# Eight-core fused layer pair: a new order of the programs of all engines up to the first attention pair

### What is the reference?

```python
# first block: x (1024 x 1024), ctx (256 x 1024), c and c_ctx (1024)
shift, scale, gate = split(silu(c) @ w_ada + b_ada)          # also for c_ctx
h  = rmsnorm(x, norm_g) * (1 + scale) + shift
hc = rmsnorm(ctx, norm_g) * (1 + scale_c) + shift_c
q, k, v, za, u, bg, cg, zc = split(h @ w_in)                 # kc, vc from hc
...                                                          # attention, gated convolution, w_out
# second block, its memory part: mem is 256 x 1024, w_kv is 1024 x 2048
k, v = split(rmsnorm(mem, g_mem_kv) @ w_kv)
...                                                          # causal mixers, memory attention, MLP, final norm
```

### What was edited?

The loads come in another order: the table of constants ahead of everything wide, rows of x between tiles of w_kv, and the context ahead of the fourth block of w_ada. The low part of the memory's first half gets a room of its own. ScalarE splits weights ahead of squaring x. VectorE's eight steps put `x_low(k)` ahead of `modulation(k + 2)` and `x_scaled(k + 2)`, and take the context's norm in between. The context's sum goes to bank 4, where the turned modulation also lies. One low part (tile 15) goes from GpSimd to VectorE.

```diff
--- before.py
+++ after.py
@@ -81,7 +81,7 @@
           "qw2": 199616, "mkv": 208480}
 
 
-FIRST = {"m_raw": 131136, "m_hi": 139328, "cond": 147520, "csig": 147584, "cond32": 147648, "acc0b": 149056,
+FIRST = {"m_raw": 131136, "m_hi": 139328, "cond": 147520, "csig": 147584, "cond32": 147648, "acc0b": 149056, "m_lo": 153152,
          "squares": 157248, "ada": 173632, "mrow": 198208, "mem_rstd": 200256, "ctx_rstd": 201280, "vkraw": 202304}
 
 
@@ -247,7 +247,8 @@
         junk2 = room("rows", BANK)
 
 
-        m_raw, m_lo = blocks(first_room("m_raw", KT * C), KT), blocks(first_room("m_raw", KT * C, R), KT)
+        m_raw = blocks(first_room("m_raw", KT * C), KT)
+        m_lo = [blocks(first_room("m_lo", 4 * C, R), 4), blocks(first_room("m_raw", 4 * C, R, at=4 * C), 4)]
         m_hi = blocks(first_room("m_hi", KT * C, R), KT)
         cond, csig = blocks(first_room("cond", 2 * KT), KT), blocks(first_room("csig", 2 * KT), KT)
         cond32 = blocks(first_room("cond32", 32 * KT), KT)
@@ -426,6 +427,10 @@
 
             return 4 * n + 2 * mem_part(n)[a] + 2
 
+        def stat_bank(name):
+
+            return bank(5, 0, C) if name == "mem" else bank(4, C, 2 * C)
+
         def turned_block(j):
 
             return bank(4, 4 * j, 4 * j + 4)
@@ -436,6 +441,7 @@
         def _(sp):
             sp.dma_start(vec[:, :], small).then_inc(S["small_in"], 16)
             sp.dma_start(cond, cond_t).then_inc(S["small_in"], 16)
+            sp.dma_start(con[:, :], consts[:, 0:C_COLS]).then_inc(S["tables_in"], 16)
             sp.dma_start(m_raw[:, 0:4, :], mem_t[:, 0:4, :]).then_inc(S["wide_in0"], 16)
 
             def tile_load(idx):
@@ -464,29 +470,28 @@
 
             mem_load(0)
             sp.dma_start(m_raw[:, 4:8, :], mem_t[:, 4:8, :]).then_inc(S["wide_in1"], 16)
-            mem_load(1)
-            sp.dma_start(con[:, :], consts[:, 0:C_COLS]).then_inc(S["tables_in"], 16)
-            for t in range(2, MEM_SLOTS):
+            for t in range(1, MEM_SLOTS):
                 mem_load(t)
             x_load(0)
             x_load(1)
             mem_load(8)
             mem_load(9)
             x_load(2)
+            mem_load(10)
             x_load(3)
-            for t in range(10, 14):
-                mem_load(t)
-            tile_load(0)
+            mem_load(11)
+            mem_load(12)
             ada_load(0)
+            mem_load(13)
             mem_load(14)
             mem_load(15)
+            ada_load(1)
+            tile_load(0)
+            ada_load(2)
             tile_load(1)
-            ada_load(1)
-            ada_load(2)
-            ada_load(3)
-            ada_load(4)
             sp.dma_start(ctxF[:, :, :], ctx_t).then_inc(S["rows_in"], 16)
-            ada_load(5)
+            for j in range(3, 6):
+                ada_load(j)
             tile_load(2)
             ada_load(6)
             ada_load(7)
@@ -612,11 +617,9 @@
                 nc.gpsimd.tensor_tensor(act_lo[:, mem_slot(t), :], act_lo_f[:, mem_slot(t), :],
                                         act_hi[:, mem_slot(t), :].bitcast(F), ALU.subtract).then_inc(S["mem_low_odd"], 1)
 
-            for t in range(1, 12, 2):
+            for t in range(1, 14, 2):
                 mem_low(t)
             split(0, 0, free=False)
-            mem_low(13)
-            mem_low(15)
             split(0, 1, free=False)
 
             for i in range(0, 4):
@@ -676,7 +679,7 @@
             def stat_rms(name):
 
                 act.wait_ge(S["ss_ready"], NORM[name] + 1)
-                nc.scalar.activation(stat_rstd[STAT[name]], bank(5, 0, C), ACT.Sqrt, bias=eps[:, 0:1], scale=1.0 / D
+                nc.scalar.activation(stat_rstd[STAT[name]], stat_bank(name), ACT.Sqrt, bias=eps[:, 0:1], scale=1.0 / D
                                      ).then_inc(S["rms_ready"], 1)
 
             def mem_high(k):
@@ -726,48 +729,56 @@
             for k in range(4):
                 mem_high(k)
             mem_weight(0)
-            stat_squares("mem", 0, m_raw)
             act.wait_ge(S["wide_in1"], 16)
             for k in range(4, KT):
                 mem_high(k)
             stat_squares("mem", 1, m_raw)
             mem_weight(1)
+            stat_squares("mem", 0, m_raw)
             mem_weight(2)
             stat_rms("mem")
             for t in range(3, MEM_SLOTS):
                 mem_weight(t)
             x0_square(0)
             x0_square(1)
-            mem_values(0)
+            mem_weight(8)
+            mem_weight(9)
             x0_square(2)
             x0_square(3)
-            mem_weight(8)
-            mem_weight(9)
+            mem_values(0)
+            mem_weight(10)
+            x0_square(4)
+            x0_square(5)
+            mem_weight(11)
             mem_values(1)
-            for k in range(4, KT):
-                x0_square(k)
-            mem_weight(10)
-            mem_weight(11)
+            x0_square(6)
+            x0_square(7)
+            mem_weight(12)
             norm_rms("x0")
-            mem_weight(12)
             mem_weight(13)
+            mem_weight(14)
             mem_values(2)
             ada_row(0)
-            mem_weight(14)
             mem_weight(15)
             ada_row(1)
             x0_high(0)
             mem_values(3)
             ada_row(2)
             x0_high(1)
+            ada_row(3)
             act.wait_ge(S["rows_in"], 16)
             for h in range(2):
                 stat_squares("ctx", h, ctxF)
-            for k in range(2, KT):
-                if k + 1 < KT:
-                    ada_row(k + 1)
-                x0_high(k)
+            x0_high(2)
+            ada_row(4)
+            x0_high(3)
+            ada_row(5)
             stat_rms("ctx")
+            x0_high(4)
+            ada_row(6)
+            x0_high(5)
+            ada_row(7)
+            x0_high(6)
 
             def ctx_gained(k):
 
@@ -775,7 +786,10 @@
                 nc.scalar.activation(ctxF[:, k, :], ctxF[:, k, :], ACT.Identity, bias=ada_shift(k, 1),
                                      scale=ada_gain(k, 1)).then_inc(S["ctx_scaled"], 1)
 
-            for k in range(KT):
+            for k in range(4):
+                ctx_gained(k)
+            x0_high(7)
+            for k in range(4, KT):
                 ctx_gained(k)
             for a in range(2):
                 act.wait_ge(S["ctx_scaled"], 13 + 4 * a)
@@ -1401,8 +1415,9 @@
             def mem_low_rows(k):
 
                 dve.wait_ge(S["hi_ready"], k + 1)
-                dve.wait_ge(S["stat_sq"], k // 4 + 1)
-                nc.vector.scalar_tensor_tensor(out=m_lo[:, k, :], in0=m_raw[:, k, :], scalar=vec_gain(V_MEMKV, k),
+                if k >= 4:
+                    dve.wait_ge(S["stat_sq"], 1)
+                nc.vector.scalar_tensor_tensor(out=m_lo[k // 4][:, k % 4, :], in0=m_raw[:, k, :], scalar=vec_gain(V_MEMKV, k),
                                                in1=m_hi[:, k, :].bitcast(F), op0=ALU.mult, op1=ALU.subtract
                                                ).then_inc(S["lo_ready"], 1)
 
@@ -1478,8 +1493,8 @@
             stat_inverse("mem")
             mem_keys_out(0)
             mem_low(4)
+            mem_values_out(0)
             mem_low(6)
-            mem_values_out(0)
             x0_add(0)
             x0_add(1)
             mem_keys_out(1)
@@ -1487,44 +1502,44 @@
             x0_add(2)
             x0_add(3)
             mem_values_out(1)
+            mem_low(10)
             for k in range(4, KT):
                 x0_add(k)
-            mem_low(10)
+            mem_low(12)
+            norm_rstd("x0")
             mem_keys_out(2)
-            norm_rstd("x0")
-            mem_low(12)
+            mem_low(14)
             mem_values_out(2)
-            mem_low(14)
+            mem_low(15)
             modulation(0)
-            mem_values_out(3)
             dve.wait_ge(S["rstd_spread"], 1)
             x_scaled(0)
+            mem_values_out(3)
+            modulation(1)
+            x_scaled(1)
             mem_keys_out(3)
-            modulation(1)
-            x_low(0)
-            x_scaled(1)
-            modulation(2)
-            x_low(1)
-            x_scaled(2)
-            stat_sum("ctx")
-            for k in range(3, KT):
-                modulation(k)
-                x_low(k - 1)
-                x_scaled(k)
-            x_low(KT - 1)
+
+            def ctx_normed(a):
+
+                h = slice(4 * a, 4 * a + 4)
+                nc.vector.tensor_tensor(ctxF[:, h, :], ctxF[:, h, :], stat_wide("ctx", 4), ALU.mult
+                                        ).then_inc(S["ctx_scaled"], 8 if a else 1)
+
+            for k in range(KT):
+                x_low(k)
+                if k + 2 < KT:
+                    modulation(k + 2)
+                    x_scaled(k + 2)
+                if k == 1:
+                    stat_sum("ctx")
+                if k == 4:
+                    stat_inverse("ctx")
+                if k in (5, 6):
+                    ctx_normed(k - 5)
```

(43 more changed lines are left out.)

### Where does the old version spend its time?

How to read it: one execution, slowest core, us unless ns; L and a number is a source line. 1 busy time by engine, 2 the same in 40 slices (tenths; PEclk the granted TensorE clock), 3 DMA queues, 4 the chain that set the end, 5 groups by cost and what they waited for, 6 DMA issues and landing times.

```text
span 1200.4 us, 14651 instructions; the slowest of 8 cores (1190.8 to 1200.4 us)
## 1 busy us (share of the span) xinstructions
PE 1135.6 (95%) x5960; PEld 948.2 (79%) x5960; DVE 695.6 (58%) x928; ACT 526.8 (44%) x736; POOL 214.0 (18%) x115
## 2 busy tenths in 40 slices
PE   5887899899999999999999998899999999999998
PEld 4875688788888888888887786687778777777886
DVE  5634387835764395528667432845450434798976
ACT  5423334333544244423445112255343435788763
POOL 2330151213312241223221332000000111000000
PEclk9898899999999999999999998899999999999889
DMA  8934442222402230142212352012130217997992
GB/s 274 331 109 144 156 111 92 98 105 70 127 19 106 88 109 18 37 158 73 72 32 90 130 208 108 1 37 105 35 124 1 105 59 250 341 336 238 335 345 92
DMA packets 31490, 158.16 MB, mean 132 GB/s; under 512 B 5048, under 2 KB 5176, under 8 KB 19392
## 3 DMA queue, kind: packets, MB, share of 16 engines
q1 hardware_dynamic: 25520, 130.36, 32.0%
q10 hardware_dynamic: 5904, 26.87, 7.0%
HBM read 147.75 MB, written 4.23 MB: 127 GB/s over the span
## 4 chain that ended last, share of the span: by engine, by line
PE 81%; DVE 11%; ACT 3%; issue 2%; DMA 2%; SPq 0%; another core or an unknown queue 0%; POOL 0%; ACTq 0%; DVEq 0%
PE ps L2243 10%; PE ps L2245 9%; PE ps L2244 9%; PE ps L2886 4%; PE ps L2891 4%; PE ps L2881 4%; PE ps L2258 4%; PE ps L2260 3%; PE ps L2262 3%; PE ps L2575 3%; PE ps L2552 3%; PE ps L2642 2%; PE ps L2644 2%; PE ps L2643 2%; PE ps L2799 2%
## 5 line engine op out<-in xcount | busy, mean ns | idle before, releaser
L2243 PE MATMUL ps<-act_hi,w_hi 128*128 128x512 f32 x480 | 190.7, 397 | 1.3 <-DVE vct L1609 0.6
L2245 PE MATMUL ps<-act_hi,w_lo 128*128 128x512 f32 x480 | 187.8, 391 | 0.0
L2244 PE MATMUL ps<-act_lo,w_hi 128*128 128x512 f32 x480 | 187.0, 390 | 0.0
L598 POOL CAST w_hi<-raw 128x1024 fp32r<-128x1024 f32 x39 | 42.3, 1085 | 407.8 <-PE ps L2245 158.8
L2245 PEld LDWEIGHTS ps<-act_hi,w_lo 128*128 128x128 f32 x480 | 90.0, 188 | 20.4
L2243 PEld LDWEIGHTS ps<-act_hi,w_hi 128*128 128x128 f32 x480 | 90.1, 188 | 18.3 <-DVE vct L1609 1.8
L2244 PEld LDWEIGHTS ps<-act_lo,w_hi 128*128 128x128 f32 x480 | 90.2, 188 | 16.1
L600 POOL TENSOR_TENSOR w_lo<-raw,w_hi 128x1024 fp32r<-128x1024 f32 x39 | 99.3, 2546 | 3.1
L902 ACT ACTIVATE pt_hi<-ps 128x640 fp32r<-128x640 f32 (+1 forms) x64 | 43.5, 679 | 127.5 <-PE ps L2552 127.5
L1716 DVE TENSOR_TENSOR pt_lo<-ps,pt_hi 128x640 fp32r<-128x640 f32 (+1 forms) x64 | 50.5, 789 | 78.2 <-ACT pt_hi L902 78.1
L2258 PE MATMUL ps<-act_hi,w_hi 128*128 128x512 f32 x128 | 53.7, 420 | 10.3 <-DVE act_lo L1466 10.3
(11 more groups left out here) (454 smaller groups left out, 2624.0 us busy)
## 6 DMA issues: line engine op xcount, KB each, us to landing
act<-in_own_halves_dram SPq DMA_DIRECT2D x54, 1024.0 KB, 8.0
raw<-in_w_stream_dram SPq DMA_DIRECT2D x40, 512.0 KB, 3.7
act_lo_f<-in_w_mem_dram SPq DMA_DIRECT2D x16, 512.0 KB, 10.8
ada<-in_w_ada_dram SPq DMA_DIRECT2D x8, 1024.0 KB, 10.1
res<-in_x_t_dram SPq DMA_DIRECT2D x4, 1024.0 KB, 15.3
res<-in_w_gate_dram SPq DMA_DIRECT2D x8, 512.0 KB, 4.3
rope_sb<-in_rope_dram ACTq DMA_DIRECT2D x4, 1024.0 KB, 4.7
stage<-in_x_t_dram ACTq DMA_DIRECT2D x8, 512.0 KB, 4.2
```

What stands on the lines that cost most here:

```text
L2243: nc.tensor.matmul(out, wh, xh, start=start, stop=False, skip_group_check=onto)
L2244: nc.tensor.matmul(out, wh, xl, start=False, stop=False, skip_group_check=onto)
L2245: return nc.tensor.matmul(out, wl, xh, start=False, stop=stop, skip_group_check=onto)
```

### What were the times without the change?

| | us |
|---|---|
| median of 3 runs | 1204.91 (1201.75 to 1206.24) |
| the profiled execution's own time | 1202.17 |
| its span on the slowest core (core 4) | 1200.4 |
| TensorE busy, whole span | 1135.6 (95%) |
| VectorE, ScalarE, GpSimd busy | 695.6, 526.8, 214.0 |

### Faster or slower?

Change in run time: +0.96%.

| | before | after |
|---|---|---|
| median, us | 1204.1 (1201.75 to 1206.24, 4 runs) | 1214.93 (1213.3 to 1219.23, 4 runs) |
| slowest core of the profiled execution, us | 1200.4 (core 4) | 1211.9 (core 7) |

The ratio is 1.0096, with a 95% interval of 1.0062 to 1.013.

A forecast was written before the change was run, and what follows sets the result against it. TensorE was taken to bound the kernel, held up in the first 147 us by chains through in-order ScalarE and VectorE. Savings of 0.5 + 8 + 11 + 3 = 22.5 us gave 1183 us, range 1173 to 1195.

The forecast's parts named there:

- The end: After the changed stages: nothing later depends on absolute time, so the whole 22.5 us saving reaches the kernel's end.
- The eight steps: TensorE's waits for x_low and a copy, plus half-clock stretches, 17.6 us in all: 11 us taken back.
- the way to the other side: Context's sum and normalising on VectorE and ScalarE's square root stall several steps over 2 us; half clock; 1208 us; slower 0.03.
- The start and the memory stage: Constants land earlier, 0.5 us saved; weights split ahead of squares of x remove most TensorE waits and slow clock, 8 us.
- the slow clock: Memory stage: after the 3.11 us gap the clock falls to half until about 65 us, some 4 us lost.
- The evacuation: Behind the eight steps: ScalarE comes free earlier, the 3.2 us wait goes, 3 us saved.

### Why was the prediction wrong?

The forecast was 1183 us, from terms that add up to 22.5 us saved (which gives 1182.4); measured were 1214.93, slower by 10.8.

**The main cause** is one exchange in VectorE's list. In seven of the eight steps VectorE now runs `x_scaled(k + 2)` (1.28 us), and in some steps a part of the context's norm, before `x_low(k + 1)`, the low part of the 128 rows of x that TensorE is waiting for. TensorE's waits for `x_low` went from 8.7 to 19.7 us in the mean of the cores. With that exchange undone in the changed kernel, and all else left, they fell to 10.1 us, and the time from the first matmul of the steps to the attention pair fell from 63.8 to 50.6 us (66.5 to 53.2 where both ran on the same chip); on that chip, on four cores of each kernel with granted clocks equal to within 0.005, the whole kernel went from 1215.8 to 1205.5 us. With the exchange alone put into the kernel before, the stretch went from 53.0 to 60.4 us, and the cores with a mean granted clock of 0.97 or more from 1185.0 to 1196.0.

At equal clock the exchange costs about 10 us and turns a gain into a loss: on one chip the median core at a clock of 0.93 to 0.945 took 1210.4 us before, 1215.3 with the change and 1204.8 with the change but `x_low` first. About 5 us of the measured 10.8 go with a lower clock on two cores, taken up under "The end".

**The eight steps: forecast 11 us saved, measured 10.9 us lost**, with the 3.2 us saved at their end already counted in (14.1 without). This is the step that failed. The prediction put the wait for `x_low` down to its place behind the next modulation, and took the new order, `x_low(k)` ahead of `modulation(k + 2)`, as taking most of it away. That is the pair of the same line and not the pair that meets in time. When the turned modulation k + 2 arrives, `x_low(k)` is long done; what TensorE wants next is `x_low(k + 1)`, which the old list had behind `modulation(k + 2)` and the new one has behind `x_scaled(k + 2)` as well. The prediction compared VectorE's 3.1 us a step with TensorE's 4.4, which says that the work fits, and not what it stands behind. The plain wait of a step is 1.96 us where it was 0.77. The sum of the loss, from the timelines: 11.0 us more waits for `x_low`; 4.3 more of 16 groups of six matmuls at half clock, each 1.22 us longer (in the kernel before 97.53 to 100.25, 2.72 us, at half clock, and 105.08 to 106.58, 1.50 us, at full), 5.2 us; less 1.8 us (mean of the cores, 2.3 on the slowest) for a copy that no longer stands behind the context's load, and less the 3.2 us of the evacuation. That is 11.2 us, where 10.9 were measured.

The Trainium skill, page "PSUM — Partial Sum Buffer", section "Engine vs sequencer instructions", says that the queues of ScalarE, VectorE and GpSimd are strictly first in, first out. The trace agrees: on core 7 VectorE sat idle 27.5 us in waits for the turned modulation and never took the `x_low` behind it, not even where its input was done at 92.24 us and VectorE stood idle for 5.73 us until 100.30; that `x_low` began at 101.89.

So there is an order that neither kernel has: `x_low(k + 1)` ahead of `modulation(k + 2)` itself. On that core four of the seven `x_low` had their input before VectorE fell idle (one by 0.02 us), and then stood behind an idle time of 3.0 to 5.7 us. In the kernel before (core 3) an `x_low` had its input at 105.43 us (104.28 plus 1.15) and began at 106.94. No run tried this order.

**The clock** multiplied it. After the waits of 4.28, 3.75 and 4.10 us TensorE's matmuls ran at half clock (1.05 us for a pair, against 0.62); after the waits of 1.96 us they did in one step (1.05) and not in another (0.62). The granted clock of 100 to 125 us fell from 0.95 to 0.86 in the mean of the cores. The prediction had this as the way to the other side, with a chance of 0.03: context's norm in the chain, steps stalled by over 2 us, half clock after each, 1208 us. The stalls and the clock came; the context's norm is the lesser part of it, and TensorE never waited for ScalarE's square root. Taken out of the steps in the changed kernel the norm saved 3.2 us of waits and gave 2.0 to 3.2 back in the wait for the evacuation, and with `x_low` first its place moved the high-clock cores by 3.0 us.

**The start and the memory stage: forecast 8.5 us saved, measured 3.2** (the steps begin at 81.5 instead of 84.7 us). The waits for split weights and turned values, 5.8 us in all, are gone, as forecast; the other part of the term, the slow clock, gave nothing back. The first tile starts at about 12 instead of 16.5 us, but must still wait for the low part that is converted in place, up to 2.11 us, and then TensorE runs the rest of it and the next matmuls at half clock (eight in 1.91 us, against 1.10 before), so the matmul with ones behind the second tile begins at 24.6 instead of 23.3 us. The wait ahead of the first step is 2.16 us, where it was 0.86. These two take 2.6 of the 5.8 us, which leaves the 3.2 measured. The half clock behind the old 3.11 us gap is gone, but work without gaps ran no faster on the whole: the granted clock from 50 to 75 us was 0.88 before and 0.85 after in the mean of the cores (0.93 to 0.85 or 0.86 on cores 0 to 3, 0.80 to 0.86 on core 7).

**The evacuation: forecast 3 us saved, measured 3.2.** ScalarE is through with the context when the first projections are done, and TensorE no longer waits.

**The end.** The shift of the stage reaches it, as forecast: TensorE's first small matmul of the attention pair comes 7.7 us later, the first clearing of the stage buffer on GpSimd 6.3, and the mean core ends 8.1 us later (1195.6 to 1203.8). The slowest core lost more, 11.5 us in the profiled pair. Cores 6 and 7 had a lower clock far behind the change: they came to the attention pair 9.1 and 5.2 us later but ended 18.2 and 13.3 us later (1193.5 and 1198.6 us before, 1211.7 and 1211.9 after), while the six others ended 5.6 us later in the mean. Windows of core 7, before:

```profile
300.00:430.00 130.00, 129.51 (x731) 112.04 (x730) 76.11 (x133) 51.28 (x86) 33.56 (x19) 1.00 0.25 79
```

and after:

```profile
300.00:430.00 130.00, 129.87 (x725) 112.79 (x724) 74.78 (x132) 50.80 (x85) 34.41 (x19) 0.98 0.25 79
```

Cores 6 and 7 had a mean clock of 0.934 to 0.942 in all four executions of the changed kernel, against 0.966 and 0.965 in the one profiled before. The slowest of the other six cores ended 5.2 us before the slowest of these two in the profiled execution, and 5.5 to 8.9 us before it in the other three, so 5 us or more of the 10.8 are theirs. Whether the change brings it on is open: on both chips of the other runs the kernel before had cores near 0.937 as well. But on one of them 26 of its 88 core records had a mean clock of 0.97 or more, where the changed kernel had none of 56 and the one with the exchange undone 2 of 56: if it is the change, it is not the exchange. What is shown for the exchange is the loss in the steps and what it makes of the time at equal clock.

With the exchange undone the rest of the change is worth 12.5 us at equal high clock (1172.5 us against 1185.0), less than forecast. On the slowest core that gain is not shown: on that chip the median was 1216.16 us against 1208.3 of the kernel before, and 1209.61 with the context's norm taken back too; on the other chip it was 1209.52 against 1213.54.

### What carries over to other kernels?

When an in-order list is rearranged in a software pipeline, write out one round in time, not in index: which event arrives, and which operation of that engine is the next one that another engine waits for. That operation goes first; one that prepares two rounds ahead goes behind it, however short both are. Then look whether the awaited operation has its inputs even before the event arrives; if so, it may belong ahead of the wait itself (not tried here). That an engine's work fits into a round says nothing about what it holds up. A wait added to TensorE costs more than its length where matmuls after it run at half clock, here 5.2 us on top of 11.0.

### What did the runs show of the hardware that was not expected?

- The same program had a granted clock of 0.95 on core 4 and 0.77 on core 6 between 50 and 75 us of one execution (x_low first, second chip), and the core at the high clock began its steps at 72.0 us and ended at 1165.5, where core 6 began at 84.4 and ended at 1207.7. Both are on one die; from 32 to 60 us core 5 had 1.00 and core 6 0.81.
- The low clocks came in pairs of cores (0 and 1, 2 and 3, 4 and 5, 6 and 7) and in levels: the mean clock of a core was mostly near 0.985, 0.96 or 0.937, with spans about 17 us apart (1172, 1188 and 1205 us for the kernel with x_low first).
- Matmuls that only keep TensorE busy while it waits for data did not bring the first tile to the end at the high clock here: eight records of them from 5.21 us on, then a granted clock of 1.00 from 11 to 17 us, waits of 0.68 and 2.11 us in the first tile, and 0.50 from 18 to 24 us, with eight matmuls in 1.91 us. With four records from 14.05 us on and no such wait eight took 1.10 us in the kernel before. On core 4 of the execution above, with the early ones but a wait of only 0.68 us, they took 1.10 us too.
